# Memory attention's banks and drains, an early logarithm, sparser norm pieces and a mask broadcast in halves

## The edit

Six edits. The score tiles of `S(5)` go to banks 1 and 4. The drain after each half's closing products (last sum of squares, its logarithm and exponential) moves into the projection that follows: after the sixth matmul of `mq(*seq[6])`, and after the tenth gate matmul of the feed-forward part. A logarithm of one column stands in the second output projection, at `j == 1`. The eight norm pieces of half 1 stand at chains 19, 20, 22, 23, 25, 26, 28, 29. The mask is broadcast in two halves of the keys, the second eight jobs after the first, with a buffer record for each.

```diff
-        Mb = self.buf("selM")
+        Mb = [self.buf(f"selM{j}") for j in range(2)]
...
+                        mset = lambda js: [Mb[h_] for h_ in sorted({(qts[j] - dl) // 8 for j in js})]
...
-                for b_ in range(2):
-                    row = self.selscr[g][b_:b_ + 1, :]
-                    src = bass.AP(tensor=row.tensor, offset=row.offset, ap=[[0, 64], [1024, 16], [1, 512]])
-                    dma(POOL, M[b_ * 64:(b_ + 1) * 64, :, :], src, r=[scrb[g]], pw=[Mb], owner=Mb)
+                spread(8)
+                later.append([8, lambda: spread(0)])
+
+            def spread(k0):
+                for b_ in range(2):
+                    row = self.selscr[g][2 * k0 + b_:2 * k0 + b_ + 1, :]
+                    src = bass.AP(tensor=row.tensor, offset=row.offset, ap=[[0, 64], [1024, 8], [1, 512]])
+                    mb = Mb[k0 // 8]
+                    dma(POOL, M[b_ * 64:(b_ + 1) * 64, k0:k0 + 8, :], src, r=[scrb[g]], pw=[mb], owner=mb)
...
-            post.setdefault(19 + ch, []).append(lambda ch=ch: ln_chunk(1, ch))
+            post.setdefault(19 + ch + ch // 2, []).append(lambda ch=ch: ln_chunk(1, ch))
...
         for j in range(4):
             wB, wBb = wget()
             iB = self.wheld[-1]
+            if j == 1:
+                op(ACT, lambda: nc.scalar.activation(out=eps[:, 6:7], in_=eps[:, 1:2], func=AF.Ln), r=[epsb], w=[self.buf("warm")])
...
         rot_mo.items, rot_mo.i = [0, 2, 3], 0
+        rot_sc.items, rot_sc.i = [1, 4], 0
...
-        while pend:
-            pend.pop(0)()
-        fm_rstd(ms_bank[0], 512, r3[0], r3b[0])
-        h3 = h3_steps(0)
+
+        def half0():
+            while pend:
+                pend.pop(0)()
+            fm_rstd(ms_bank[0], 512, r3[0], r3b[0])
+            h3.extend(h3_steps(0))
+
         rot_mo.items, rot_mo.i = [0, 1, 2, 3], 0
-        mq(*seq[6], hooks={9: [lambda: pop_h3(3)], 15: [lambda: pop_h3(2)]})
+        rot_sc.items, rot_sc.i = [2, 3], 0
+        mq(*seq[6], hooks={5: [half0], 9: [lambda: pop_h3(3)], 15: [lambda: pop_h3(2)]})
...
-        while pend:
-            pend.pop(0)()
         assert not h3
-        fm_rstd(ms_bank[1], 512, r3[1], r3b[1])
-        h3 = h3_steps(1)
+
+        def half1():
+            while pend:
+                pend.pop(0)()
+            fm_rstd(ms_bank[1], 512, r3[1], r3b[1])
+            h3.extend(h3_steps(1))
...
+                        if jb == 0 and tc == 0 and cc == 0 and kc == 9:
+                            half1()
```

More of the change, by code:

```diff
@@ L992, in mask @@
                         md = mdiag(dl, j0)
+                        mset = lambda js: [Mb[h_] for h_ in sorted({(qts[j] - dl) // 8 for j in js})]
                         if md is not None:
                             p4 = pvw.rearrange("p (b j n) -> p b j n", j=2, n=128) if j0 == 0 else pvw.rearrange("p (j n) -> p j n", n=128)
-                            op(DVE, lambda: nc.vector.tensor_tensor(out=p4, in0=p4, in1=md, op=ALU.mult), r=[Mb], w=[Ptb[pj]])
+                            op(DVE, lambda: nc.vector.tensor_tensor(out=p4, in0=p4, in1=md, op=ALU.mult), r=mset(range(j0, 4)), w=[Ptb[pj]])
                         else:
@@ L998, in mask @@
                                 pw_ = Pt[pj][:, j * 128:(j + 1) * 128]
-                                op(DVE, lambda: nc.vector.tensor_tensor(out=pw_, in0=pw_, in1=M[:, qts[j] - dl, j * 128:(j + 1) * 128], op=ALU.mult), r=[Mb], w=[Ptb[pj]])
+                                op(DVE, lambda: nc.vector.tensor_tensor(out=pw_, in0=pw_, in1=M[:, qts[j] - dl, j * 128:(j + 1) * 128], op=ALU.mult), r=mset([j]), w=[Ptb[pj]])
                 def pvf(pj, dl=dl, j0=j0, n_=n_, last=last):
@@ L1072, in build @@
         AT.close()
-        self.free([bonusb, impb, sc2b, m8b, selbfb, selTb, Mb] + Ptb[0:NP_ - 2] + oc1b + oc0b + ocbb + rdb + stgb)
+        self.free([bonusb, impb, sc2b, m8b, selbfb, selTb] + Mb + Ptb[0:NP_ - 2] + oc1b + oc0b + ocbb + rdb + stgb)
         A.close()
```

## The computation

```python
for l in range(DEPTH):
    h = rms_norm(x, norm_mix[l]);  z = h @ w_in[l]
    # 8 heads in 2 groups: compressed, selected and window attention, gated
    o_cmp, p_cmp = compressed_attention(q, k_cmp, v_cmp, slopes)
    sel_idx = select_blocks(p_cmp, T)              # top 16 of 32 key blocks
    o_slc = selected_attention(q, rms_norm(ksl), vsl, sel_idx, slopes)
    o_win = window_attention(q, rms_norm(kw), vw, slopes)
    o_conv = conformer_conv(u, conv_w[l], conv_b[l], ln_g, ln_b)   # layer norm, silu
    x = x + concatenate([o_nsa, o_conv]) @ w_out[l]
    # memory cross-attention: 4 heads of 128, 256 memory tokens
    q = rms_norm(rms_norm(x) @ w_mq);  s = q @ k.T * 128 ** -0.5
    x = x + (softmax(s) @ v) @ w_mo[l]
    x = x + (silu(h3 @ w_gate) * (h3 @ w_up)) @ w_down      # h3 = rms_norm(x)
```

## Where the time went without the edit

| what | before |
|---|---|
| time, median (range) of 3 runs | 1785.75 us (1785.73 to 2019.35) |
| profiled execution, its own time | 1786.37 us |
| its span, slowest core (6) | 1785.1 us |
| spans of the 8 cores | 1775.4 to 1785.1 us |
| PE busy over the span | 1697.7 us (95%) |
| DVE, ACT busy | 689.4, 507.3 us |
| 785 to 807 us (first six heads) | PE busy 21.37 of 22 us, granted clock 1.00 |
| 807 to 835 us (closing products, half 0) | PE busy 22.92 of 28 us, granted clock 0.88 |
| 835 to 848 us, 848 to 870 us | PE busy 10.43 of 13 us, 18.96 of 22 us, granted clock 1.00 |
| 870 to 880 us (feed-forward begins) | PE busy 9.95 of 10 us |

### Profiler output for the unedited kernel

One profiled execution on the slowest core, in us unless ns is written; L12 is line 12 of the kernel. 1 busy time (PEld: TensorE's weight loads), 2 busy tenths in 40 slices (PEclk: granted clock), 3 DMA queues, 4 the chain that ended last, 5 costly groups with the idle time before them and its releaser, 6 DMA issues.

```text
span 1785.1 us, 27630 instructions; the slowest of 8 cores (1775.4 to 1785.1 us)
## 1 busy us (share of the span) xinstructions
PE 1697.7 (95%) x9911; PEld 879.1 (49%) x10054; DVE 689.4 (39%) x1266; ACT 507.3 (28%) x829; POOL 84.9 (5%) x161
## 2 busy tenths in 40 slices
PE   4899999999798899998999999999999999999999
PEld 1364656555587764443444444444444444444444
DVE  2324132011667667744623324150505142332415
ACT  3261344140788786675300000000000000000000
POOL 4000000000000000000000000000000000000000
PEclk9899999999999999999999999999999999999999
DMA  9912367342463675621342433424434244243325
GB/s 148 168 24 48 72 118 122 68 88 41 88 128 72 127 184 141 118 48 31 64 88 55 95 66 76 95 50 92 79 63 95 56 86 88 55 95 67 76 48 189
DMA packets 46131, 156.71 MB, mean 88 GB/s; under 512 B 5104, under 2 KB 17968, under 8 KB 32688
## 3 DMA queue, kind: packets, MB, share of 16 engines
q0 software_dynamic: 22544, 130.20, 39.2%
q1 hardware_dynamic: 23456, 24.75, 4.8%
HBM read 265.92 MB, written 8.45 MB: 154 GB/s over the span
## 4 chain that ended last, share of the span: by engine, by line
PE 88%; DVE 4%; issue 3%; ACT 3%; DMA 2%; POOL 0%; DVEq 0%; ACTq 0%; POOLq 0%
PE psum L1373 17%; PE psum L1371 17%; PE psum L1391 16%; PE psum L468 16%; PE psum L1061 5%; PE psum L475 3%; PE psum L978 3%; PE psum L807 3%; DMA arena<-xk 2%; PE psum L870 2%; PE psum L1297 1%; PE psum L1246 1%; DVE arena L1124 1%; DVE arena L515 1%; ACT arena L981 1%
## 5 line engine op out<-in xcount | busy, mean ns | idle before, releaser
L1124 DVE TENSOR_TENSOR arena<-psum,arena 128x512 f32<-128x512 f32 x448 | 309.1, 691 | 103.7 <-DVE arena L1124 48.0
L468 PE MATMUL psum<-arena 128*128 128x512 bf16 (+2 forms) x1600 | 313.8, 355 | 8.8 <-DVE arena L515 5.2
L1373 PE MATMUL psum<-arena 128*128 128x512 bf16 x1381 | 316.0, 379 | 1.4
L1371 PE MATMUL psum<-arena 128*128 128x512 bf16 x1380 | 316.0, 379 | 1.5
L1391 PE MATMUL psum<-arena 128*128 128x512 bf16 x1379 | 304.0, 379 | 1.5
L1378 ACT ACTIVATE arena<-psum 128x512 bf16<-128x512 f32 x88 | 52.5, 597 | 824.0 <-PE psum L1371 810.8
L1379 DVE TENSOR_TENSOR arena<-psum,arena 128x512 bf16<-128x512 f32 x88 | 60.9, 692 | 536.1 <-PE psum L1371 411.2
L468 PEld LDWEIGHTS psum<-arena 128*128 128x128 bf16 x1600 | 147.1, 100 | 166.7 <-issue 23.8
L1391 PEld LDWEIGHTS psum<-arena 128*128 128x128 bf16 x1408 | 137.8, 98 | 166.1
L1373 PEld LDWEIGHTS psum<-arena 128*128 128x128 bf16 x1408 | 137.7, 98 | 166.2
L1371 PEld LDWEIGHTS psum<-arena 128*128 128x128 bf16 x1408 | 137.8, 98 | 165.9
(11 more groups left out here) (139 smaller groups left out, 977.2 us busy)
## 6 DMA issues: line engine op xcount, KB each, us to landing
arena<-wall POOLq DMA_DIRECT2D x102, 1024.0 KB, 10.2
arena<-wall POOLq DMA_DIRECT2D x10, 864.0 KB, 8.8
arena<-xk POOLq DMA_DIRECT2D x32, 256.0 KB, 46.4
arena<-xo SPq DMA_DIRECT2D x32, 256.0 KB, 7.6
y<-arena SPq DMA_DIRECT2D x32, 256.0 KB, 2.7
arena<-arena SPq DMA_DIRECT2D x64, 64.0 KB, 4.3
arena<-selscr POOLq DMA_DIRECT2D x4, 1024.0 KB, 11.6
arena<-arena SPq DMA_DIRECT2D x16, 144.0 KB, 3.4
```

The lines of the kernel that those rows point to most:

```text
L468: op(PE, lambda: nc.tensor.matmul(bank[psi][:, 0:n], lhsT=wt[:, kc, cc * 128:(cc + 1) * 128], rhs=rhs(kc), start=(kc == 0), stop=(kc == 15 ...
L1124: op(DVE, lambda: nc.vector.tensor_tensor(out=dst, in0=bank[psi][:, :], in1=dst, op=ALU.add), r=[bankb[psi]], w=[xrb[d][tc]])
L1371: op(PE, lambda: nc.tensor.matmul(bank[pg][:, :], lhsT=wgt[:, kc, cc * 128:(cc + 1) * 128], rhs=h3T[tc][kc // 4][:, kc % 4, :], start=(kc ...
L1373: op(PE, lambda: nc.tensor.matmul(bank[pu][:, :], lhsT=wut[:, kc, cc * 128:(cc + 1) * 128], rhs=h3T[tc][kc // 4][:, kc % 4, :], start=(kc ...
```

## Expected

TensorE was taken as nearly always busy in the three changed stages, so only gaps could be won: 3.5 + 0.9 + 2.1 + 1.2 + 0.8 = 8.5 us, 1785.75 - 8.5 = 1777.2 us; predicted 1777 us, 1770 to 1784.

## Timing with the edit

Change in run time: -0.68%.

| | before | after |
|---|---|---|
| time, median (range) of 6 runs | 1785.55 us (1782.8 to 2019.35) | 1772.12 us (1770.93 to 1774.89) |
| ratio after to before, 95% interval | | 0.9932 [0.9919, 0.9946] |
| span of the profiled execution, slowest core | 1785.1 us (core 6) | 1771.9 us (core 7) |
| spans of the 8 cores | 1775.4 to 1785.1 us | 1765.1 to 1771.9 us |

The kernel became 0.7% faster.

What follows compares the result with a forecast made beforehand.

Steps and rivals of the forecast that it cites:

- the drains: After each half's closing products: next stage's matmuls run first, winning 0.9 us at the first and 2.1 us at the second.
- the norm pieces: Output projection: fewer norm pieces for each chain take at most the 1.5 us of eight waits; counted 0.8 us.
- the scores of the sixth memory head in banks 1 and 4: First half's closing products: scores go out at once, ending a 3.3 us wait and slow clock behind it; counted 3.5 us.
- left part of the gap in place: Closing products still wait for adds of banks 0, 2 and 3, which VectorE, held by the softmax product, gives back late.
- covered by ten matmuls in bank 4: 2.1 us: Second drain, last product's end (868.29) to first feed-forward matmul (870.43): ten matmuls fill it, 2.1 us won.
- the first drain: After the first half: query projection may run first but, sharing bank 0, starts after the last add; 0.9 us won.
- Early logarithm: The 1.28 us table load stood ahead of the first head's normalization, with TensorE waiting behind it; 1.2 us won.
- at most the 1.5 us of eight waits: Upper bound set on the gain from fewer norm pieces for each chain, of which 0.8 us was counted.
- since no wait for the mask's transfer shows: 0: Mask halves: they take no wait off the path, so their gain was counted as 0.
- The way to the other side: Mask's second transfer, on the weights' queue, holds a weight block back some 10 us, eating the gain: 1788 us.

## Looking back

### Why the prediction was right or wrong

The forecast was 1777.2 us from a gain of 8.5 us, put as 1777 with 1770 to 1784. The time was 1772.12 us, inside; the gain was 13.4 us between the medians, 12.1 us by the ratio. The direction and the main part were right, and the sum was short by about a third. Its terms were further off than their sum: the drains were counted 1.3 us too high and the norm pieces 1.1 us too low, which cancel by luck.

**Main cause.** The largest part of the gain is the scores of the sixth memory head in banks 1 and 4, out of the banks that the closing products use in turn. With that line alone taken out of the changed kernel it took 1779.03 us instead of 1772.12, and the stretch from the first closing product to the first gate matmul 60.2 us instead of 55.8 on the median core. The forecast had 3.5 us for it, the stages say 4.4. The two times are 6.9 us apart, but each was measured beside runs of its own of the kernel before; the ratios to it, 0.9958 and 0.9932, give 4.6 us.

The mechanism was the one forecast: the scores waited 3.3 us for a residual add, then a product 0.9 to 1.2 us for the exponential that frees its bank, and the clock fell behind them. The forecast left part of the gap in place and gave the clock no price of its own, and here the 3.5 us were short. One wait of 1.7 us for an add is what stayed, which makes some 2.5 us of waiting won, and the lower clock went wholly: granted clock under 1 on all eight cores before and with the line out, 1.00 on all eight after. The same 89 matmuls took 19.79 instead of 21.45 us of busy time, another 1.7 us.

The Trainium skill, "TensorE: Matmul & The Clock Gate", Part 1, says that the gate knows two states, 1.2 and 2.4 GHz. The chain agrees: four products took 1.87 us in the slow stretch and 0.88 us in the fast. (A granted clock of 0.81, which is neither, comes up in the last section.)

**Drains.** The forecast counted 0.9 us for the first and 2.1 us for the second, 3.0 in sum. With both put back the stages gave 1.7 us. The step that failed is the second drain "covered by ten matmuls in bank 4: 2.1 us": it priced the whole pause, but the three sums of squares in it are TensorE's own work, 0.65 us, and only moved; the feed-forward part grew by 0.7 us. At the first drain the same holds, for 0.4 us are left of the 0.9 us (from the last residual add of the half to the next half's first closing product 17.92 us on core 6 before, 17.51 us on core 7 after). No run puts back one drain alone; the 1.7 us are for both, and they are seen in the stages, not in the whole time (ratios 0.9937 and 0.9932, intervals that overlap).

**Early logarithm.** A logarithm of one column, put ahead in the output projection, so that the load of ScalarE's table for it doesn't stand ahead of the first head's normalization. 1.2 us forecast, 1.3 us seen, on every core, from the first query projection to the first closing product (31.3 us before, 30.0 us after). No run has it alone. The stretch stayed at 31.3 us with the norm pieces alone and with the mask halves alone, and at 30.0 us in the changed kernel without the bank line, the drains or the halves, so only the logarithm is left as its cause. The Trainium skill, "ScalarE: Activation LUTs", section "What ACT_TABLE_LOAD costs", gives about 1283 ns for the load itself and a drain in addition. The trace has 1.28 us for the load, and taking it off the path brought 1.3 us; no drain in addition shows.

**Sparser norm pieces.** The eight pieces of a norm by VectorE beside the chains of the output projection, two chains in three instead of every one. 0.8 us forecast, 1.9 us seen, the same with the pieces alone (120.8 against 122.8 us). The step that failed is "at most the 1.5 us of eight waits": the printed waits were taken as an upper bound. The better source is the chain: in the kernel before VectorE came round every 2.06 us where the eight matmuls of a chain need 1.73 us, and six such chains make 2.0 us.

**Mask halves.** The step "since no wait for the mask's transfer shows: 0" failed in the stage. No matmul waits for the mask. But its two transfers of 1,024 KB fill the DMA engines (their queue took 95.9% of them over 5 us), and TensorE stands 2.7 to 3.8 us for something that the profile puts down to "issue". By the traces that is its next block of instructions: a packet of 16,384 bytes on the instruction queue lands 1.4 to 1.9 us before TensorE goes on, in all 56 core traces that have the gap; no run tests it by changing the fetch. With the second broadcast left out the wait was gone on seven of eight cores (0.2 us on the other), and attention took 200.05 us on the median core instead of 203.4. With the halves the wait is 2.1 to 3.5 us (median 2.4) over four profiles, in one piece 2.7 to 4.9 us (median 2.9) over three; attention differs by 1.5 us between the two. In the time this part is not shown: with the halves alone the kernel took 0.9993 [0.9982, 1.0004] of before, and with the mask back in one piece the changed kernel kept its ratio of 0.9932.

**The way to the other side**, a weight block held back by some 10 us through the second half of the broadcast, 1788 us: it did not happen. The output projection, which would wait for it, was shorter (120.9 us for 122.8).

The parts come to 4.4 + 1.7 + 1.3 + 1.9 + 1.5 = 10.8 us of the 12.1, and the span of the median core fell by 10.9 us. What is left, some 1 us, is within the interval of the ratio (9.6 to 14.5 us). It need have no cause of its own: the slowest core of before had come to attention at 448.9 us where the median core came at 443.9.

### What to carry to other kernels

Where two kinds of work take PSUM banks in turn, put the one that must not wait into banks that no slower reader holds; a gap of 3 us costs more than itself where the clock falls behind it. When work is moved into a gap, take off what the moved instructions themselves cost the engine. A wait that the profile gives to "issue" beside DMA engines taken over 95% is worth a look for a packet on an instruction queue and a run with that transfer left out, and for gains of 1 to 2 us compare stages core by core, since the slowest core's time moves by more from run to run.

### What the runs showed of the hardware

A broadcast on the software DMA queue made TensorE stop 2.7 to 3.8 us (4.9 us on one core of the run with the sparser pieces alone) though no matmul waited for it; without it 150 instead of 76 matmuls were done in the same 10 us on one core. In all 56 core traces with this stop a packet of 16,384 bytes on an instruction queue ends 1.4 to 1.9 us before TensorE goes on, and the later the packet starts, the longer the stop.

The granted clock also fell where TensorE had no pause. With the mask halves alone, core 0, 720 to 745 us (PE busy, granted clock, DMA share, GB/s):

```profile
720.00:745.00 25.00, 25.00 (x105) 0.89 0.88 145
```

```profile
730.00:732.00 2.00, 2.00 (x10) 0.81 1.10 164
```

TensorE was busy for all of the 25 us, yet the output projection took 125.6 us on this core instead of 122.8. The second row is one of the windows of 2 us from 728 to 740 us, in each of which the granted clock is 0.81, neither the full clock nor the half of it that follows a pause. It was so on cores 0 to 3 in that run, all the cores of one die, each between 726 and 744 us of its own span, and on cores 2 and 3 with the mask in one piece again (123.3 and 123.6 us instead of 120.9). The other cores ran the same instructions at 1.00 there, so the edit alone doesn't explain it. No run here shows the cause.
